# Tail of the selected branch: where the gated weights, the block choice, the key tiles and the projection weights stand

## The chip, the cores and the metric

One core of a Trainium2 chip runs the whole step in one launch. Its engines run beside each other, each through its own list of instructions in order: TensorE (PE in the profile; PEld is its weight load), VectorE (DVE), ScalarE (ACT), GpSimd (POOL) and SyncE (SP). Two engines issue transfers here: SP for ordinary ones, POOL for the gathers by index. The metric is the time of one execution on the device in microseconds (us), lower is better.

## The reference

One decoder layer for a prompt of 1024 tokens and for 8 samples that each add one token to a past of 4096. Two groups of heads work on the same normalised input: sparse attention (NSA: a compressed, a selected and a window branch) and a state space layer (S5) with a gated unit behind it. Their outputs are normalised, joined and projected; memory attention and a SwiGLU block follow. What bears on the change, cut:

```python
# samples: choose 64-token blocks by the weights of the compressed branch, then attend to them
ps = p.sum(3).reshape(B, S, G, nbs, CMP_PER_SEL).sum(-1)
_, idx = lax.top_k(score, min(N_SEL, nbs))
kv_past = pool_r[layer, phys, jp % bpp, :, :, gi, :]      # gathered from the paged cache
o_s = sel_attention(q, kv, idx, valid, qpos, table)
# S5: gated unit behind the states
g = jax.nn.gelu(y)
out = g * jax.nn.sigmoid(g @ glu_w.astype(f32) + glu_b.astype(f32))
# both groups, normalised, through one projection
m = jnp.concatenate([rmsnorm(o_nsa, grp_g[:NSA_WIDTH]), rmsnorm(o_ssm, grp_g[NSA_WIDTH:])], axis=-1)
return m @ w_out
```

## The kernel before

All in float32. The order of work on every engine is written out by hand: each engine's block runs through the same lists, and semaphores tie them together. PSUM is four slots of two banks, handed out in the fixed order of `psum_plan` (L185 on): a product may open its slot only when the one four places ahead of it has been copied out (`open_`, `read_out`, `free`).

*The attention loop* goes over 136 units (`attention_units`): for each of 8 token tiles one unit for the compressed branch and then, for each of 8 heads, one with all keys so far and one with the window. In unit a, TensorE makes the scores of unit a, the transposes of unit a-2 and the value products of unit a-3. Between them, at the units that `BETWEEN` (L98 to L100) names, stands the samples' compressed branch: 32 lines of the past are gathered, weighted and summed ("sT", units 3 to 96), projected ("sP", b = 0 to 7), then scores ("sc"), their softmax and the sums by block ("sps", "scT"), the values and the choice by two rounds of eight maxima on VectorE ("sov", "ix1"), and the row numbers of the chosen lines ("ix2"). Token tile 6 is units 102 to 118, token tile 7 is 119 to 135.

*The gathers.* With the row numbers there, POOL fetches 16 lots of lines of the selected cache (`gather`, L1568): number n for sample n//2 and key head n%2, each 120 lines of 8 KB and one new row of 1 KB. They go through a ring of three buffers (`gring`). Gather n (n of 3 and more) waits until key tile n-3 has been transposed on TensorE ("gT", n-3) and values n-3 have been copied on VectorE (`selected_values`, L2667, the instruction at L2671).

*The tail* follows the loop. TensorE takes the list `TAIL` (L124 to L128): "glu" m is the gated unit's product for 128 of 512 columns (24 matmuls), "n0" i the transposes of the attention output of token tile i, "gT" n key tile n, "wT", "wS", "wP", "wO", "wU" the samples' window branch, "ss" 0 and 1 the sums of squares over the gated unit's output (they need all four gated tiles squared on ScalarE), "halves" the split of the attention output into a rounded part and a rest on ScalarE, and "gS" the selected scores, taken in three pieces. ScalarE first makes eight squares of the attention output (`output_square`) and then follows `TAIL` too: it copies the key tiles out of PSUM, makes sigmoids for "glu", roots for "ss". VectorE has an order of its own (L2676 to L2760): values 0 to 2, the scales of the outputs, the biases, output copies (`output_features`), the gated units, values, the window softmax; behind "ss" three reciprocals (L2735), four subtractions for the rests, four state features (L2744), the first weight half (`weights_lo(0)`), and then the selected softmax. Behind that come value products ("gP", "gO", "gU"), the samples' output and the output projection, whose weights are split in a rounded part (`weights_hi`, ScalarE) and a rest (`weights_lo`, VectorE).

*SP's stream* (L671 to L749) loads weight tiles into a ring of four: input projection, memory, then four tiles of the gated unit (`first_glu`), eight of the output projection (`first_wo`), and so on. At `first_glu` it waits for the scores of the last unit; behind the first two gated tiles come 16 transfers for the samples' window, then the other two; output tile m follows when gated product m is done.

## Time and profile before

| | |
|---|---|
| median of 3 runs | 2094.05 us (2092.49 to 2099.48) |
| the profiled execution | 2088.38 us, span 2086.6 us |
| TensorE busy in the span | 1895.2 us (91%) |
| VectorE, ScalarE, POOL busy | 961.9 (46%), 653.4 (31%), 142.0 us (7%) |
| mean granted TensorE clock | 0.946 of full speed |
| DMA | 151.77 MB, mean 73 GB/s |

A row of the timeline gives the start in us from the span's start, the length, engine, line, operation, what it writes and reads with its shape, and the number of instructions merged; in brackets stands the idle time before it and what ended that. Lines are often those of helpers (L762 every matmul, L766 every transpose, L1630 every activation, L2164 every two-operand operation of VectorE), and "A" is one large region that holds most tiles, so a step is known by its shape and place. PEclk is the granted TensorE clock, 1.00 being 2.4 GHz and 0.50 being 1.2 GHz. A window's DMA share can go a little above 1, since a packet counts where it starts.

### The profile page before, as it was taken

The page shows a single profiled execution, that of the slowest core. Times are in us where ns is not written, and L with a number is a line of the kernel's source. Part 1 is how long each engine was busy: PE and PEld are TensorE (multiplying, and loading weights), DVE is VectorE, ACT ScalarE, POOL GpSimd, SP SyncE. Part 2 cuts the span into 40 slices and gives each one's busy share as a digit, 9 for nine tenths or more (in the row PEclk, how much of TensorE's full clock was granted, in tenths as well). Part 3 has the DMA queues.
Part 4 walks back from the last instruction along what each step waited for, and adds up shares of the span by engine and source line. Part 5 has one row for each costly group of instructions (what it writes and reads, how often), then busy time and mean ns, then how long its engine had stood idle before and what let it go on. Part 6 is the DMA issues. An engine that isn't in the chain of part 4 may idle for free. (4 is left out here: it accounts for less than half of the span.)

```text
span 2086.6 us, 29362 instructions
## 1 busy us (share of the span) xinstructions
PE 1895.2 (91%) x11796; PEld 1662.3 (80%) x11796; DVE 961.9 (46%) x2328; ACT 653.4 (31%) x1262; POOL 142.0 (7%) x211
## 2 busy tenths in 40 slices
PE   6799999677899999867989799899999999999996
PEld 5486556476889998647976668899999999999996
DVE  6936980466777765442240826323232323232325
ACT  4022211733455665542250446111111111111122
POOL 2000110301111000120010400000000000000000
PEclk9899999868999999988989999999999999999997
DMA  6050020424433002971320401111111111111102
GB/s 167 27 174 6 31 83 34 134 101 132 132 122 114 19 2 62 230 165 44 128 81 30 132 1 46 54 43 49 43 49 43 49 45 50 50 47 46 46 16 82
DMA packets 126845, 151.77 MB, mean 73 GB/s; under 512 B 12896, under 2 KB 110352, under 8 KB 120536
## 3 DMA queue, kind: packets, MB, share of 16 engines
q1 hardware_dynamic: 110648, 72.33, 12.1%
q0 software_dynamic: 14336, 72.24, 11.5%
q10 hardware_dynamic: 1728, 5.34, 0.7%
q8 instruction: 95, 1.56, 0.3%
q14 instruction: 38, 0.31, 0.0%
HBM read 141.75 MB, written 12.32 MB: 74 GB/s over the span
## 5 line engine op out<-in xcount | busy, mean ns | idle before, releaser
L762 PE MATMUL PS<-A 128*128 128x64 f32 (+13 forms) x3568 | 640.3, 349 | 23.3 <-issue 15.4
L762 PEld LDWEIGHTS PS<-A 128*128 128x128 f32 (+4 forms) x3568 | 465.1, 184 | 179.9 <-issue 83.1
L1630 ACT ACTIVATE A<-PS 128x256 f32<-128x256 f32 (+18 forms) x397 | 213.4, 551 | 488.3 <-PE PS L762 327.1
L766 PE MATMUL PS<-ident,A 128*128 128x128 f32 (+6 forms) x1466 | 222.3, 293 | 78.1 <-ACT A L1630 25.0
L2164 DVE TENSOR_TENSOR A<-A 128x16 f32<-128x16 f32 (+14 forms) x288 | 215.4, 755 | 122.3 <-ACTq L1975 59.1
L766 PEld LDWEIGHTS PS<-ident,A 128*128 128x128 f32 (+6 forms) x1466 | 176.8, 146 | 110.4 <-DVE A L2164 21.0
L762 PE MATMUL PS<-hH,wL 128*128 128x384 f32 (+1 forms) x1056 | 226.4, 320 | 1.2 <-DVE hL L2164 1.2
L762 PE MATMUL PS<-hH,wH 128*128 128x384 f32 (+1 forms) x1056 | 226.1, 319 | 0.0
L762 PE MATMUL PS<-hL,wH 128*128 128x384 f32 (+1 forms) x1056 | 225.7, 319 | 0.0
L2164 DVE TENSOR_TENSOR wL<-wRaw,wH 128x1024 fp32r<-128x1024 f32 (+2 forms) x76 | 82.2, 1082 | 205.3 <-ACT wH L1630 205.2
L762 PEld LDWEIGHTS PS<-hH,wL 128*128 128x128 f32 x1056 | 171.2, 188 | 2.6 <-issue 1.3
L762 PEld LDWEIGHTS PS<-hH,wH 128*128 128x128 f32 x1056 | 171.7, 188 | 0.0
L762 PEld LDWEIGHTS PS<-hL,wH 128*128 128x128 f32 x1056 | 171.1, 188 | 0.0
L1630 ACT ACTIVATE A<-A,st 128x640 f32<-128x640 f32 (+9 forms) x149 | 116.2, 781 | 72.1 <-DVE st L2603 69.0
L2164 DVE TENSOR_TENSOR A<-A,PS 128x768 f32<-128x768 f32 (+2 forms) x136 | 82.4, 640 | 118.1 <-PE PS L762 115.5
L1630 ACT ACTIVATE wH<-wRaw 128x1024 fp32r<-128x1024 f32 (+2 forms) x76 | 71.7, 943 | 189.4 <-PE PS L762 189.4
L762 PE MATMUL PS<-gH,wL 128*128 128x384 f32 x528 | 114.2, 325 | 8.0 <-DVE A L2987 4.9
L762 PE MATMUL PS<-gH,wH 128*128 128x384 f32 x528 | 111.6, 320 | 0.0
L762 PE MATMUL PS<-gL,wH 128*128 128x384 f32 x528 | 111.3, 319 | 0.0
L2164 DVE TENSOR_TENSOR gRaw<-gRaw,PS 128x768 f32<-128x768 f32 (+1 forms) x44 | 28.5, 688 | 177.7 <-PE PS L762 177.7
L770 PE MATMUL PS<-ident,A 128*128 128x128 f32 x512 | 77.2, 315 | 33.1 <-DVE A L2164 32.9
L770 PEld LDWEIGHTS PS<-ident,A 128*128 128x128 f32 x512 | 68.6, 164 | 37.6 <-DVE A L2164 37.4
(283 smaller groups left out, 1932.9 us busy)
## 6 DMA issues: line engine op xcount, KB each, us to landing
wRaw<-in_ffn_wi SPq DMA_DIRECT2D x44, 512.0 KB, 3.9
wRaw<-in_ffn_wo SPq DMA_DIRECT2D x28, 384.0 KB, 3.1
A<-in_cache_mem_kv POOLq DMA_DIRECT2D x16, 512.0 KB, 4.0
A<-in_x_prompt SPq DMA_DIRECT2D x8, 512.0 KB, 7.1
A<-in_w_in SPq DMA_DIRECT2D x8, 512.0 KB, 9.9
A<-in_xkv SPq DMA_DIRECT2D x8, 512.0 KB, 4.0
A<-bias_by_distance POOLq DMA_DIRECT2D x8, 512.0 KB, 3.9
A<-out SPq DMA_DIRECT2D x16, 256.0 KB, 5.1
```

The lines of the kernel that those rows point to most:

```text
L762: return nc.tensor.matmul(out, lhsT=lhsT, rhs=rhs, start=start, stop=stop, skip_group_check=True)
L766: return nc.tensor.transpose(out, in_, ident[b:b + n, b:b + n])
L770: return nc.tensor.matmul(out, lhsT=in_, rhs=ident[:, :], is_transpose=True, start=start, stop=stop, skip_group_check=True)
L1630: return a_.activation(out, in_, func, **kw)
L2164: return v.tensor_tensor(out, a, b, op)
```

## The change

1. The eight "sP" stand at units 99 to 106, one in each unit; before at 99, 101, ... 113. The choice follows at units 109, 111, 114 and 117; before at 122, 124, 127 and 130.
2. The gated unit's weights leave SP's ring and get a place of their own (`gluW`). SP issues their four transfers as soon as "sov" is done, ahead of its wait for the last scores; TensorE waits for all four at each gated product.
3. In `TAIL` the key tiles 0 to 2 stand ahead of gated product 0, and key tiles 8 to 12 ahead of the sums of squares, key tile 13 right behind them. VectorE copies values 8 to 12 ahead of the reciprocals, 13 and 14 between them, and 15 behind the four subtractions.
4. The 16 window transfers follow on SP directly behind the last scores. The first four tiles of the output projection wait for key tile 9 in place of the four gated products.
5. On VectorE the state features and the first weight half stand behind the first half of the selected softmax (one feature) and behind its second half (three and the weight half); before, all stood ahead of it.

```diff
--- before.py
+++ after.py
@@ -96,8 +96,10 @@
 SUMS_AT = 2
 LINE_AT = {SUMS_AT + 3 * n: n for n in range(4 * DB)}
 BETWEEN = {a + 1: [("sT", n)] for a, n in LINE_AT.items()}
-BETWEEN.update({SUMS_AT + 3 * 4 * DB + 1 + 2 * b: [("sP", b)] for b in range(DB)})
-BETWEEN.update({122: ["sc"], 124: ["sps", "scT"], 127: ["sov", "ix1"], 130: ["ix2"]})
+LAST_SUM = SUMS_AT + 3 * 4 * DB
+BETWEEN.update({LAST_SUM + 1 + b: [("sP", b)] for b in range(DB)})
+BETWEEN.update({LAST_SUM + DB + n: keys for n, keys in
+                ((3, ["sc"]), (5, ["sps", "scT"]), (8, ["sov", "ix1"]), (11, ["ix2"]))})
 
 
 def ffn_items():
@@ -121,10 +123,10 @@
 
 
 
-TAIL = [("glu", 0), ("gT", 0), ("gT", 1), ("gT", 2)] + [("n0", i) for i in range(4)]
+TAIL = [("gT", 0), ("gT", 1), ("gT", 2), ("glu", 0)] + [("n0", i) for i in range(4)]
 TAIL += [("glu", 1), ("gT", 3)] + [("n0", i) for i in range(4, NT)]
 TAIL += [("wT", b) for b in range(DB)] + [("gT", 4), "wS", ("gT", 5), ("glu", 2), "wP", ("gT", 6), "wO", ("gT", 7), ("glu", 3)]
-TAIL += ["wU", ("gT", 8), ("gT", 9), ("ss", 0), ("ss", 1), "halves"] + [("gT", n) for n in range(10, 14)]
+TAIL += ["wU"] + [("gT", n) for n in range(8, 13)] + [("ss", 0), ("ss", 1), ("gT", 13), "halves"]
 TAIL += [("gS", 0, 2), ("gT", 14), ("gS", 2, 3), ("gT", 15), ("gS", 3, 4)]
 SELECTED = ["gP", "gO", "gU", "oT0", "oT1"]
 
@@ -371,6 +373,7 @@
         wU = at(28800, 2 * P)
         gU = at(8224, 2 * P)
         oF = at(0, 4, TC)
+        gluW = [at(2048 + 512 * m, 4, P) for m in range(4)]
         junkR = at(26720, D)
         scr = at(42400, 512)
         junk2 = at(29792, D)
@@ -512,6 +515,7 @@
         s5_built = sem("s5_built")
         s5_states = sem("s5_states")
         hs_ready = sem("hs_ready")
+        glu_in = sem("glu_in")
         rows_early = sem("rows_early")
         rows_late = sem("rows_late")
         u_moved = sem("u_moved")
@@ -621,11 +625,6 @@
         first_q = len(stream)
         for m in range(4):
             weights_in(m)
-        first_glu = len(stream)
-        for m in range(2):
-            stream.append((glu_w[0][:, m * P:(m + 1) * P], 4, ("glu", m, 1)))
-        for m in range(2, 4):
-            stream.append((glu_w[0][:, m * P:(m + 1) * P], 4, ("glu", m, 1)))
         first_wo = len(stream)
         for m in range(8):
             stream.append((wo_[:, m * P:(m + 1) * P], KD, ("wo", m, 1)))
@@ -724,24 +723,28 @@
                 if it - NS in split_number:
 
                     sp.wait_ge(w_lo, split_number[it - NS] + 1)
-                elif it == first_glu:
+                elif it == first_wo:
 
                     sp.wait_ge(rows_saved, 64)
                     for b in range(DB):
                         sp.dma_start(bass.AP(s_kv_win.tensor, b * WIN * 256, [[256, WIN - 1], [1, 256]]),
                                      bass.AP(cache_kv_win.tensor, (b * WIN + 1) * 256, [[256, WIN - 1], [1, 256]])).then_inc(win_stored, 16)
                     sp.dma_start(bass.AP(s_kv_win.tensor, (WIN - 1) * 256, [[WIN * 256, DB], [1, 256]]), win_row).then_inc(win_stored, 16)
+                    full(sp, "sov")
+                    for m in range(4):
+                        sp.dma_start(gluW[m], glu_w[0][:, m * P:(m + 1) * P].rearrange("(k p) n -> p k n", p=P)).then_inc(glu_in, 16)
                     full(sp, ("SC", len(AT) - 1))
-                elif it >= NS and not first_glu < it < first_glu + NS:
+                elif it >= NS and not first_wo < it < first_wo + NS:
 
                     full(sp, stream[it - NS][2])
-                if it == first_glu + 2:
+                if it == first_wo:
 
                     sp.wait_ge(win_stored, 16 * (DB + 1))
                     for b in range(DB):
                         rows = s_kv_win[0, b].rearrange("(p r) c g d -> p r c (g d)", r=4)
                         sp.dma_start(wK[:, b], rows[:, :, 0]).then_inc(nbuf_in, 16)
                         sp.dma_start(wV[:, b], rows[:, :, 1]).then_inc(nbuf_in, 16)
+                    full(sp, ("gT", 9))
                 cols_ = src.shape[1]
                 ring_slot = wRaw[:, it % NS] if it in split_number else wring[:, it % NS].rearrange("p k n -> p (k n)")
                 sp.dma_start(ring_slot[:, 0:kt * cols_]
@@ -776,7 +779,7 @@
                 pe.wait_ge(w_loaded[it % NS], 16 * (it // NS + 1))
                 return wring[:, it % NS]
 
-            def dense(stage, tiles, kts, rhs):
+            def dense(stage, tiles, kts, rhs, weights=None):
 
                 for m in tiles:
                     a, b = (stage, m, 0), (stage, m, 1)
@@ -785,7 +788,7 @@
                     outs = [chunked(a)[:, 0], chunked(a)[:, 1], chunked(b)[:, 0]]
                     k, last = 0, sum(kts) - 1
                     for n, kt in enumerate(kts):
-                        w = next_weights()
+                        w = weights if weights is not None else next_weights()
                         for kk in range(kt):
                             r = rhs(k)
                             for c in range(3):
@@ -1085,7 +1088,8 @@
             def sample_tail(key):
 
                 if key[0] == "glu":
-                    dense("glu", [key[1]], [4], lambda k: yF[:, k])
+                    pe.wait_ge(glu_in, 64)
+                    dense("glu", [key[1]], [4], lambda k: yF[:, k], gluW[key[1]])
                 elif key[0] == "n0":
                     output_transposes(key[1])
                 elif key[0] == "gT":
@@ -2726,33 +2730,37 @@
             selected_values(6)
             selected_values(7)
             gated_units(3)
-            for n in (8, 9):
+            for n in range(8, 13):
                 selected_values(n)
             read_out(dve, ("ss", 0))
             read_out(dve, ("ss", 1))
             for c in range(3):
                 columns = RS[:, c * CH:min(TC, (c + 1) * CH)]
                 own.step(v.reciprocal(columns, columns))
-                selected_values(10 + c)
+                if c < 2:
+                    selected_values(13 + c)
             for k in range(4):
                 dve.wait_ge(m_hi, 1 + k)
                 own.step(tt(mAL[:, k, 0:T].rearrange("p (i t) -> p i t", t=P), oNT[:, :, k],
                             mH[k][:, 0:T].rearrange("p (i t) -> p i t", t=P), ALU.subtract))
-            selected_values(13)
+            selected_values(15)
             own.settle()
-            for k in range(4):
+
+            def state_features(k):
+
                 v.scalar_tensor_tensor(mRaw[1 + k], oF[:, k], cols[:, 52 + k:53 + k], RS, ALU.mult, ALU.mult)\
                     .then_inc(m_ready, 1)
-                if k == 1:
-                    selected_values(14)
-            weights_lo(0)
-            selected_values(15)
+
             full(dve, "gS")
             two = lambda x: x.rearrange("p (a c) -> p a c", a=2)
             flatS = Ps[0:64].rearrange("p a c -> p (a c)")
             softmax_in(two(flatS), two(slot("gS")[0:64])[:, :, 0:4 * SK],
                        two(sbias[0:64].rearrange("p a c -> p (a c)")), "gS")
+            state_features(0)
             softmax_out(3, flatS).then_inc(pw_ready, 1)
+            for k in range(1, 4):
+                state_features(k)
+            weights_lo(0)
 
             def state_lo(k):
```

## Rows read from the trace of the kernel before

**Rows 1.** the page, its first line: the span of the profiled execution

```profile
span 2086.6 us, 29362 instructions
```

**Rows 2.** windows (us; busy and count of PE, PEld, DVE, ACT, POOL; PEclk, DMA share, GB/s)

```profile
700.00:785.00 85.00, 84.83 (x703) 80.79 (x703) 53.89 (x225) 54.38 (x112) 0.00 (x0) 1.00 0.01 2
785.00:812.00 27.00, 24.65 (x155) 22.36 (x155) 15.93 (x66) 12.27 (x25) 0.00 (x0) 0.81 0.00 1
838.00:961.00 123.00, 87.53 (x724) 59.17 (x723) 53.35 (x101) 59.64 (x91) 21.63 (x27) 0.86 0.76 168
...
855.00:862.00 7.00, 6.21 (x12) 3.75 (x13) 3.36 (x6) 0.00 (x0) 0.00 (x0) 0.53 1.10 229
...
903.00:910.00 7.00, 6.84 (x12) 3.85 (x13) 0.00 (x0) 1.39 (x2) 0.53 (x1) 0.55 0.97 207
```

**Rows 3.** timeline of PE, 780 to 962 us (columns: start, us, instruction, [idle before])

```profile
834.97 10.01 PE L762 MATMUL PS<-A 128*128 128x64 f32 x50
...
855.79 10.02 PE L762 MATMUL PS<-A 128*128 128x384 f32 x24 [2.35 <-DVE oNT L2164]
...
878.30 7.11 PE L762 MATMUL PS<-A 128*128 128x384 f32 x24
...
903.16 10.24 PE L762 MATMUL PS<-A,ones 128*128 128x384 f32 x24 [4.31 <-ACT A L1630]
...
926.18 1.82 PE L766 MATMUL PS<-ident,A 121*64 121x121 f32 x8 [10.29 <-DMA A<-new_selected_row]
```

**Rows 4.** timeline of ACT, the same stretch

```profile
846.95 0.29 ACT L1630 ACTIVATE st<-st,eps_c 128x1 f32<-128x1 f32 x1
...
849.72 2.95 ACT L1630 ACTIVATE A<-PS 64x968 f32<-64x968 f32 x3
...
902.04 1.06 ACT L1630 ACTIVATE A<-A 128x1032 f32<-128x1032 f32 x1
...
913.82 3.88 ACT L1630 ACTIVATE mAH<-oNT 128x1024 fp32r<-128x1024 f32 x4
```

**Rows 5.** timeline of DVE, the tail from 860 us

```profile
867.11 2.48 DVE L2164 TENSOR_TENSOR oNT<-PS,cols 128x512 f32<-128x512 f32 x4 [8.75 <-PE PS L766]
...
914.02 2.55 DVE L2735 RECIPROCAL A<-A 128x384 f32<-128x384 f32 x1 [14.62 <-ACT A L1630]
...
921.60 4.61 DVE L2164 TENSOR_TENSOR mAL<-oNT,mAH 128x1024 fp32r<-128x1024 f32 x4
...
926.50 2.49 DVE L2744 SCALAR_TENSOR_TENSOR mS<-A,cols 128x1032 f32<-128x1032 f32 x2
...
933.85 1.22 DVE L2164 TENSOR_TENSOR wLm<-wRaw,wHm 128x1024 fp32r<-128x1024 f32 x1
...
938.84 1.16 DVE L2462 CUSTOM_DVE_ANT_0 A<-PS,A 64x968 f32<-64x968 f32 x1 [3.44 <-PE PS L762]
...
941.45 0.15 DVE L2471 TENSOR_SCALAR st<-st 64x1 f32<-64x1 f32 x1 [1.26 <-ACT A L1630]
...
953.13 1.87 DVE L2164 TENSOR_TENSOR A<-PS,gates 8x512 f32<-8x512 f32 x3 [10.59 <-PE PS L766]
```

**Rows 6.** timeline of POOL, 660 to 962 us: issues of gathers 3, 11 and 12

```profile
846.10 1.04 POOL L1571 DMA_INDIRECT A<-in_cache_kv_sel,line  x1 [22.47 <-PE PS L766]
...
900.11 1.01 POOL L1571 DMA_INDIRECT A<-in_cache_kv_sel,line  x1 [7.72 <-DVE A L2671]
...
901.98 1.00 POOL L1571 DMA_INDIRECT A<-in_cache_kv_sel,line  x1 [0.30 <-issue]
```

**Rows 7.** DMA issues (us to landing last): gather 12, then gather 13 alone

```profile
A<-in_cache_kv_sel,line POOLq DMA_INDIRECT x1, 11.0
...
A<-in_cache_kv_sel,line POOLq DMA_INDIRECT x1, 7.4
```

**Rows 8.** DMA, 822.5 to 830 us in total; then the gathers' queue, 852.5 to 862.5

```profile
DMA packets 300, 1.67 MB, mean 222 GB/s; under 512 B 98, under 2 KB 98, under 8 KB 98
...
q0 software_dynamic: 333, 1.81, 82.8%
```

## The prediction

> **What bounds the kernel now.** I read the page first, then TensorE's timeline of the stretch that the change touches, then the other engines there, then the DMA. The profiled execution lasted 2088.38 us, its span 2086.6 us [rows 1], and the median of the three runs is 2094.05 us. I add my sum to the profiled execution and carry the same difference over to the median, which is 5.7 us higher.
>
> The change works on two places: the end of the attention loop (785 to 838 us) and the tail behind it (838 to 961 us), where the eight samples fetch their chosen cache lines. In the loop TensorE is the bound: it is busy all the time, at full clock, and the DMA engines are idle; only where the blocks are chosen does it lose time, at a mean clock of 0.81 [rows 2]. In the tail it is busy 87.5 of 123 us, and the DMA share is 0.76 [rows 2]. The timeline says which waits end last there [rows 3]. TensorE waits 2.35 us before the gated product 1, 4.31 us before the sums of squares at 903.16 (for ScalarE, which squares the last gated tile), and 10.29 us, until 926.18, for a gathered line: key tile 13. That last wait is the one the change aims at. Gather 13 was issued late because the copy that frees its buffer, of values 10, stands on VectorE behind the first of three reciprocals, which began only at 914.02 [rows 5]. From the last score product VectorE starts the softmax of the selected branch at 938.84 [rows 5], and everything up to the output projection hangs on that instant. So the question is: when can that softmax start after the change?
>
> **The change part by part.**
>
> *Choice of blocks 13 units earlier.* The spacing of its four steps stays the same (3, 2, 3 and 3 units apart), and so does the work. The stall moves from token tile 7 to token tile 6. Its size before: 27 us at clock 0.81 is 5.1 us lost, and 2.35 us of 27 is idle [rows 2], together 7.5 us. I take it as equal in the new place, cost 0; bounds half as long and half as long again, -3.7 to +3.7 us. The eight "sP" products stand in every unit now and not in every second, the same eight. The first three gathers and the gated weights then fall into a stretch where the DMA engines are idle [rows 2], so they are hidden. SP waits for "sov" before it issues the gated weights; behind it on SP stand only the window loads, which wait for the last scores anyway. Without that cover the four transfers would cost TensorE a wait at the gated product 0.
>
> *Key tiles 0 to 2 ahead of gated product 0.* TensorE can transpose them at 837.9 us (the row from 834.97 ends at 844.98, and the gated product in it takes 7.11 us at full clock [rows 3]). Gathers 3 to 5 then go out at about 839 instead of 846.10 us [rows 6], 7 us earlier. But three of the four PSUM slots are now taken, and gated product 0 needs two. The first comes free when ScalarE has copied key tile 0 out, and ScalarE stands in its eight squares until 847.24; a copy is 2.95/3 = 0.98 us [rows 4]. So product 0 starts at 848.2, after an idle stretch, where before it ran straight behind the loop. Product 1 ran at 10.02 us after 2.35 us of idling, at half clock (mean clock 0.53 in 855 to 862 [rows 2, 3]); I take that for product 0 now: end 858.3. Two transposes and two of VectorE's copies out of them (2.48 us for four [rows 5]) later, product 1 starts at 860.0 and, with TensorE busy and the clock back, takes 7.11: end 867.1 against 865.8. Step: **+1.3 us**. Bounds: product 0 at full clock, -1.6; both slow, +4.2.
>
> *From there to key tile 9* the order is as before and TensorE is the limit (gated product 2 runs without a wait [rows 3]). Gathers 3 to 5 land earlier, but their key tiles keep their places behind product 1, the window's transposes and the window scores, so gathers 6 to 8, which need those buffers, go out no earlier: the 7 us are not carried on. Everything keeps the +1.3.
>
> *Key tiles 10 to 12 and values 10 to 12 ahead of the sums of squares.* Gather 11 goes out at 900.11 + 1.3 = 901.4 and gather 12 at 903.3 [rows 6]. Before, the sums of squares stood ahead of those tiles. Now they wait for gather 12, and the last square, on ScalarE, stands behind the copy of key tile 12. An undisturbed gather lands 7.4 us after issue [rows 7]; of that, 983 KB (120 lines of 8 KB) at 1.67 MB in 7.5 us (0.222 MB/us, gathers alone [rows 8]) are 4.4 us, so 3.0 us are fixed. Right behind key tile 9, at 900, SP now sends four projection tiles of 512 KB. In 852.5 to 862.5, where both queues had work, the gathers moved 1.81 MB in 10 us, 82.8% of the engines' time [rows 8]: 0.181 MB/us, 5.4 us a gather. Gather 11 lands at 901.4 + 3.0 + 5.4 = 909.8, gather 12 at 915.3. Bounds: the 11.0 us from issue that gather 12 took before [rows 7] gives 914.3; an equal split is a rival below. Then the transposes of key tile 12 at low clock 1.8 us (as at 926.18 [rows 3]), the copy 1.0, the last square 1.06 [rows 4]: the sums of squares start at 919.2, not at 903.16, **16.0 us later**.
>
> Which share of the DMA engines a gather keeps beside the projection tiles is where the Trainium skill speaks against the change. DMA: Bandwidth & Descriptors, section Queues, rings and completion order, says that each engine takes the queues in turn, a packet at a time, which read as equal turns of equal packets would halve the gathers' rate. The rows [rows 8] show no halving, the gathers keeping four fifths, and the text sets packets at several descriptors each, so that packet sizes decide; the equal split is the slower rival below.
>
> *What the sums of squares drive.* From their start to the end of the last subtraction (921.60 + 4.61 [rows 5]) VectorE took 926.21 - 903.16 = 23.05 us, three copies of values among it; now there are two within and one behind, the same. So it is free for the softmax at 919.2 + 23.1 = 942.3. ScalarE's four halves (3.88 us [rows 4]) come 2 us later in this stretch, behind key tile 13, but VectorE reaches the subtractions 7.8 us after they begin. The other way into the softmax, the scores: the sums end at 919.2 + 10.2 = 929.4 [rows 3], key tile 13 and its copy 931.4, halves 935.3, one weight tile 1.0, two copies 2.0, the last scores 1.8: 940.1. VectorE is last, by 2 us; gathers 13 to 15 go out at 905, 911 and 918 and have landed by 932. The wait of 10.29 us thus goes, and the reciprocals take its place.
>
> *State features and the first weight half behind the softmax.* This takes 2 x 2.49 + 1.2 = 6.2 us off VectorE ahead of it. One feature (1.25 us) falls into the 1.26 us in which VectorE waits for the exponential, three features and the weight half (5.0 us) into the 10.59 us before 953.13 [rows 5]. Cost 0; if the covers were gone, +1.2 and +5.0.
>
> **Sum:** 942.3 - 938.84 = **+3.5 us**, 2091.9 us by the profiled execution, 2097.5 us by the median.
>
> **The rivals.**
>
> *Slower: the projection tiles take an equal share (2102.7 us).* For it: SP's four tiles, 2.1 MB, are all queued at 900, where before each waited for a gated product of its own. Against it: the gathers' share of 82.8% [rows 8]. From 904.4 the gathers 11 and 12 need 8.8 us of all engines and the tiles still 1.6 MB / 0.222 = 7.2 us. At halves the tiles are through at 918.8, the gathers at 918.8 + 1.6 = 920.4 instead of 915.3: +5.1, total +8.6 us. It decides from a gather share below about two thirds (+6.3 us in all). A longer stall in the loop (+3.7) gives nearly the same, 2101.2 us.
>
> *Faster: the clock holds and the choice is cheaper (2086.9 us).* Product 0 at full clock takes 2.9 us off. The sums of squares took 10.24 us after 4.31 us of idling, where as many matmuls take 7.11 at full clock: 3.1 us off, if key tiles 10 to 12 keep TensorE awake. Gather 12 by the bound of before is 1.0 off, and half the stall in the loop 3.7: 3.5 - 10.7 = -7.2 us. For it: token tile 6 has 896 keys where tile 7 has 1024, so VectorE's other work beside the choice is shorter there. Against it: the clock was 0.55 in 903 to 910 after a shorter pause than will stand there now [rows 2], and without the gain in the loop it is -3.5 us, no difference that shows.
>
> *The change does not do what its order says:* gathers 3 to 5 sooner, but nothing behind them sooner. That is part of my forecast, not a case of its own.
>
> **How the numbers follow.** Chances: forecast 0.58, slower rival 0.28, faster rival 0.14. About 0.3%, 6.3 us, is what a measurement of this kernel can tell from no change. The forecast's own bounds (-2.9 - 1.0 to +2.9 about +3.5, and some of the loop's 3.7) reach from 2093 to 2102 us, nearly all within 0.3%; most of the slower rival is above, most of the faster one between -7 and -3. Faster 0.11, same 0.56, slower 0.33. The range takes in both rivals' times and a little of the loop's bound beyond the slower one: 2087 to 2105 us.
>
> **What would show it.** Right: gathers 3 to 5 at about 839 to 843; gated product 0 at 848 after a pause; gathers 6 to 8 within 2 us of before; the sums of squares only after gather 12, near 919; no 10 us wait for key tile 13; the selected softmax near 942, started by VectorE's own queue. Wrong: sums of squares before 912, gathers 6 to 8 much earlier, or a loop whose end moves by over 3 us.

## The result, and the profile after

The changed kernel takes 2107.84 us, the median of 8 runs (2098.33 to 2108.80), against 2094.01 (2089.97 to 2099.48, 8 runs) before. The ratio over all runs is 1.0052, with a 95% interval of 1.0037 to 1.0067: slower by some 11 us (the means of the eight runs, 2105.4 and 2094.3, are 11.0 apart; the medians are further apart, since the changed kernel's runs lie in two groups, of which below). A later set of 7 runs gave 1.0060, 1.0037 to 1.0083. By that ratio the time is 2094.05 x 1.0052 = 2104.9 us, at the very edge of the range of the prediction (2087 to 2105 us); the median by itself, 2107.84, is above it. The forecast was slower by 3.5 us, too little to show; what came is three times that, and clear of the noise.

The profiled execution lasted 2100.98 us, 12.6 more than the one before. The line of the page that answers to [rows 1]:

```profile
span 2099.2 us, 29363 instructions
```

TensorE's timeline of the changed kernel's tail (columns as in [rows 3]; the lines of helpers have moved by 3 or 4, so L765 is the old L762). The loop ends where the first row begins, at 844.37:

```profile
844.37 2.65 PE L769 MATMUL PS<-ident,A 121*64 121x121 f32 x24
...
854.80 9.90 PE L765 MATMUL PS<-A 128*128 128x384 f32 x24 [7.78 <-ACT A L1634]
...
866.67 7.18 PE L765 MATMUL PS<-A 128*128 128x384 f32 x24 [0.23 <-DVE oNT L2168]
...
910.42 1.82 PE L769 MATMUL PS<-ident,A 121*64 121x121 f32 x8 [4.04 <-DMA A<-new_selected_row]
...
919.83 1.82 PE L769 MATMUL PS<-ident,A 121*64 121x121 f32 x8 [7.60 <-DMA A<-new_selected_row]
...
925.02 1.82 PE L769 MATMUL PS<-ident,A 121*64 121x121 f32 x8 [3.37 <-DMA A<-new_selected_row]
...
928.86 8.73 PE L765 MATMUL PS<-A,ones 128*128 128x384 f32 x24 [2.01 <-ACT A L1634]
...
973.02 1.20 PE L765 MATMUL PS<-mAH,wLm 128*128 128x384 f32 x3 [0.93 <-DVE mAL L2168]
```

The wait of 10.29 us for key tile 13 [rows 3] is gone. In its place stand waits for the gathers of key tiles 10, 11 and 12 (4.04, 7.60 and 3.37 us, together 15.0), all ahead of the sums of squares, which thus start 84.5 us behind the loop's end, where it was 65.3 before (903.16 - 837.87 [rows 3]).

VectorE's timeline of the changed kernel behind them, to be held against [rows 5]:

```profile
938.21 2.55 DVE L2739 RECIPROCAL A<-A 128x384 f32<-128x384 f32 x1 [12.78 <-ACT A L1634]
...
945.39 4.56 DVE L2168 TENSOR_TENSOR mAL<-oNT,mAH 128x1024 fp32r<-128x1024 f32 x4
...
950.21 1.15 DVE L2466 CUSTOM_DVE_ANT_0 A<-PS,A 64x968 f32<-64x968 f32 x1
...
951.47 1.27 DVE L2751 SCALAR_TENSOR_TENSOR mS<-A,cols 128x1032 f32<-128x1032 f32 x1
...
964.99 1.87 DVE L2168 TENSOR_TENSOR A<-PS,gates 8x512 f32<-8x512 f32 x3 [6.35 <-PE PS L769]
```

The softmax of the selected branch (950.21) has no idle time ahead of it: VectorE's own queue starts it, 105.8 us behind the loop's end, where it was 101.0: **4.9 us later**. Where the 12.6 us of this pair of profiles are: 4.9 from the loop's end to the softmax, 0.5 from there to the output projection (22.8 us against 961.16 - 938.84 = 22.3), 0.7 behind it, and 6.5 ahead of the loop's end (844.37 against 837.87). Those 6.5 lie in code that is the same in both kernels, from 417 us to the first sP product: 303.0 us at a clock of 0.85 in the changed kernel, 295.7 us at 0.89 before. The windows of the changed kernel (columns as in [rows 2]), up to the first sP product and from there to the last score product, some 7.5 us ahead of the loop's end:

```profile
416.70:719.70 303.00, 265.60 (x1892) 248.06 (x1893) 209.89 (x761) 133.70 (x339) 33.26 (x35) 0.85 0.32 107
719.70:836.90 117.20, 115.17 (x896) 108.64 (x896) 71.15 (x299) 70.53 (x140) 4.69 (x6) 0.96 0.16 35
```

The same two stretches before:

```profile
417.10:712.80 295.70, 256.59 (x1893) 238.94 (x1893) 209.72 (x761) 133.94 (x339) 33.26 (x35) 0.89 0.33 109
712.80:830.30 117.50, 115.15 (x895) 108.19 (x895) 71.12 (x299) 70.18 (x140) 4.70 (x6) 0.96 0.09 21
```

The second row of each holds the whole choice of blocks. By these two profiles the choice costs the same early and late (117.2 and 117.5 us). So one pair of profiles explains about 5 of 11 us, and shows a difference elsewhere that the change can hardly have made. The experiments had to say what the rest is.

### The profile page after: what moved, and what is told of

Its sections match the earlier page's. It is cut to its first block and busy times, and to the rows that moved or that the text cites. A ratio compares the mean times of both kernels' runs of the same rounds, so it can differ in the third digit from the quotient of the medians.

```text
span 2099.2 us, 29363 instructions
## 1 busy us (share of the span) xinstructions
PE 1906.6 (91%) x11796; PEld 1675.1 (80%) x11796; DVE 962.0 (46%) x2328; ACT 653.7 (31%) x1262; POOL 142.0 (7%) x211
## 5 line engine op out<-in xcount | busy, mean ns | idle before, releaser
L765 PE MATMUL PS<-A 128*128 128x64 f32 (+14 forms) x3568 | 641.9, 347 | 26.2 <-issue 13.6
L765 PEld LDWEIGHTS PS<-A 128*128 128x128 f32 (+4 forms) x3568 | 467.2, 183 | 182.6 <-issue 87.5
L1634 ACT ACTIVATE A<-PS 128x640 f32<-128x640 f32 (+17 forms) x397 | 213.6, 551 | 498.6 <-PE PS L765 325.4
L769 PE MATMUL PS<-ident,A 128*128 128x128 f32 (+6 forms) x1466 | 227.9, 299 | 80.9 <-ACT A L1634 21.3
L769 PEld LDWEIGHTS PS<-ident,A 128*128 128x128 f32 (+6 forms) x1466 | 180.8, 150 | 113.2 <-DVE A L2168 20.8
L765 PE MATMUL PS<-hH,wL 128*128 128x384 f32 (+1 forms) x1056 | 226.5, 320 | 1.2 <-DVE hL L2168 1.2
L765 PE MATMUL PS<-hH,wH 128*128 128x384 f32 (+1 forms) x1056 | 226.2, 320 | 0.0
L765 PE MATMUL PS<-hL,wH 128*128 128x384 f32 (+1 forms) x1056 | 225.8, 319 | 0.0
L765 PEld LDWEIGHTS PS<-hH,wL 128*128 128x128 f32 x1056 | 171.2, 188 | 2.6 <-issue 1.3
L765 PEld LDWEIGHTS PS<-hH,wH 128*128 128x128 f32 x1056 | 171.8, 188 | 0.0
L765 PEld LDWEIGHTS PS<-hL,wH 128*128 128x128 f32 x1056 | 171.2, 188 | 0.0
L1634 ACT ACTIVATE A<-A,st 128x640 f32<-128x640 f32 (+9 forms) x149 | 116.2, 781 | 71.9 <-DVE st L2607 66.8
L765 PE MATMUL PS<-gH,wL 128*128 128x384 f32 x528 | 114.2, 325 | 8.0 <-DVE A L2995 4.9
L773 PE MATMUL PS<-ident,A 128*128 128x128 f32 x512 | 82.6, 329 | 32.1 <-DVE A L2168 31.9
L765 PE MATMUL PS<-gH,wH 128*128 128x384 f32 x528 | 111.7, 320 | 0.0
L765 PE MATMUL PS<-gL,wH 128*128 128x384 f32 x528 | 111.4, 319 | 0.0
L773 PEld LDWEIGHTS PS<-ident,A 128*128 128x128 f32 x512 | 73.7, 172 | 36.5 <-DVE A L2168 36.3
```

The lines of the kernel that those rows point to most:

```text
L765: return nc.tensor.matmul(out, lhsT=lhsT, rhs=rhs, start=start, stop=stop, skip_group_check=True)
L769: return nc.tensor.transpose(out, in_, ident[b:b + n, b:b + n])
L773: return nc.tensor.matmul(out, lhsT=in_, rhs=ident[:, :], is_transpose=True, start=start, stop=stop, skip_group_check=True)
L1634: return a_.activation(out, in_, func, **kw)
```

## The experiments

Two theories for the missing part: the earlier choice costs something that this one profile doesn't show; or all of it is the tail. The table gives for each kernel the profiled time, the stretch from first sP to last score with the time in it at the low clock (summed over finer windows), how far behind the last score the sums of squares and the selected softmax start, and the timed ratio to before. The starts are counted from bounds rounded to 0.1 us.

| kernel | profiled us | sP to last score (low clock), us | to sums | to softmax | ratio, 95% |
|---|---|---|---|---|---|
| before | 2088.38 | 117.5 (10.2) | 72.9 | 108.5 | 1 |
| after | 2100.98 | 117.2 (10.2) | 92.0 | 113.3 | 1.0052, 1.0037 to 1.0067 |
| after, again | 2108.79 | 127.5 (30.7) | 90.3 | 113.2 | 1.0060, 1.0037 to 1.0083 |
| e1, choice early alone | 2095.25 | 125.7 (27.3) | 69.3 | 104.6 | 1.0029, 1.0013 to 1.0044 |
| e2, sums first | 2107.30 | 127.6 (30.7) | 72.6 | 108.4 | 1.0021, 1.0007 to 1.0035 |
| e3, projection weights later | 2105.06 | 123.1 (17.1) | 88.8 | 111.6 | 1.0036, 1.0024 to 1.0048 |
| e5, tail alone | 2100.03 | 117.7 (10.2) | 89.8 | 111.1 | 1.0025, 1.0012 to 1.0038 |
| e6, e1 with the choice split | 2096.16 | 117.8 (10.2) | 72.0 | 107.3 | 0.9991, 0.9979 to 1.0003 |
| e7, dense sP alone | 2097.66 | 120.6 (13.7) | 73.4 | 109.9 | 1.0005, 0.9992 to 1.0019 |
| v1, key tile 10 only | 2092.56 | 115.9 (0.0) | 77.4 | 106.5 | 0.9976, 0.9962 to 0.9990 |
| v2, tail mended, choice late | 2084.70 | 117.6 (10.2) | 74.3 | 101.2 | 0.9969, 0.9955 to 0.9983 |
| v3, v2 with the choice split | 2086.47 | 117.5 (10.2) | 74.2 | 101.2 | 0.9969, 0.9957 to 0.9981 |
| e8, tail mended, choice early and split | 2089.56 | 119.4 (13.7) | 73.4 | 102.1 | 0.9967, 0.9951 to 0.9983 |

**e1: the loop's part of the change alone, put into the kernel before.**

```diff
-BETWEEN.update({SUMS_AT + 3 * 4 * DB + 1 + 2 * b: [("sP", b)] for b in range(DB)})
-BETWEEN.update({122: ["sc"], 124: ["sps", "scT"], 127: ["sov", "ix1"], 130: ["ix2"]})
+LAST_SUM = SUMS_AT + 3 * 4 * DB
+BETWEEN.update({LAST_SUM + 1 + b: [("sP", b)] for b in range(DB)})
+BETWEEN.update({LAST_SUM + DB + n: keys for n, keys in
+                ((3, ["sc"]), (5, ["sps", "scT"]), (8, ["sov", "ix1"]), (11, ["ix2"]))})
```

> The kernel before with only the choice of blocks and the eight sP products moved 13 units earlier; nothing else of the change. Theory (the loss sits in the tail, where the sums of squares wait for gather 12): the stall of the choice only moves, so the loop ends within 2 us of before (837.9 us in the profile before, apart from where the clock is low ahead of unit 99) and the time is that of before within 3 us. Rival (part of the 10 us is lost in the loop): 4 us or more above before.

2100.42 us, ratio 1.0029 (1.0013 to 1.0044): +6.1 us. The rival was right. The profile says how: 125.7 us from first sP to last score, 8.2 more than before, TensorE busy for 123.0 of them, and a clock of 0.89 in place of 0.96. One profile is one execution, but the mean granted clock is on record for every timed execution: 0.9379 on average over the 12 of e1, against 0.9429 over the 32 of before that were timed beside them. The window of e1 for that stretch:

```profile
716.10:841.80 125.70, 123.01 (x896) 115.95 (x896) 71.21 (x299) 70.54 (x140) 4.72 (x6) 0.89 0.12 25
```

**e5: the counterpart, the changed kernel with the old places of the choice.**

```diff
-LAST_SUM = SUMS_AT + 3 * 4 * DB
-BETWEEN.update({LAST_SUM + 1 + b: [("sP", b)] for b in range(DB)})
-BETWEEN.update({LAST_SUM + DB + n: keys for n, keys in
-                ((3, ["sc"]), (5, ["sps", "scT"]), (8, ["sov", "ix1"]), (11, ["ix2"]))})
+BETWEEN.update({SUMS_AT + 3 * 4 * DB + 1 + 2 * b: [("sP", b)] for b in range(DB)})
+BETWEEN.update({122: ["sc"], 124: ["sps", "scT"], 127: ["sov", "ix1"], 130: ["ix2"]})
```

> The changed kernel with one part undone: the choice stands at units 122 to 130 again and the sP products in every second unit. Theory (after the first four runs: the early choice costs about 6 us because TensorE stays at the low clock for longer behind it, and the tail costs about 5): from the first sP product to the last score 115 to 118 us, 4 to 8 us faster than the changed kernel, 3 to 5 us above before. Rival (the early choice cost its 6 us by chance of the clock in those runs): within 2 us of the changed kernel.

2100.03 us, ratio 1.0025 (1.0012 to 1.0038): +5.2 us, which is the tail's part. Its own profile shows 2.6 us of it at the softmax (111.1 against 108.5), the low end of that interval; half of the way to the changed kernel's 113.3 is the clock, gated product 0 taking 8.76 us here and 9.90 there. The two parts together, 0.29% and 0.25%, make 0.54%, the whole of the change (0.52 and 0.60%): they add within their intervals of some 0.15% each, and no third part is needed.

**The changed kernel once more**, for the clock in the loop, and to see whether the 6.5 us ahead of the choice come again.

> The changed kernel once more, for a second profile and for times beside the others. Theory: 8 to 12 us above before; from the first sP product to the last score 117 to 128 us, and if over 122 then with 15 us or more of low clock there; the selected softmax 112 to 114 us after the last score. Rival (the first profile's extra low clock ahead of unit 99 belongs to the change): low clock between the first score and the first sP product 85 us or more again.

2104.46 us (7 runs, 2101.81 to 2110.30, three of them above 2108). From 417 us to the first sP the low clock stood for 81 us, where it was 88.6 in the first profile of this kernel and 65.5 before. The ten kernels of the table whose code there is also the same had 70 to 81; that includes e6 (81.4), which is timed as before and has no room for it. So that stretch varies from execution to execution; that the change sets it is not shown. Behind it this profile differs from the first one of the same kernel: 127.5 us at a clock of 0.88 where the first had 117.2 at 0.96. The stretch from the pauses of the choice on, in windows of the first profile:

```profile
760.00:770.00 10.00, 9.06 (x37) 8.10 (x38) 7.72 (x32) 2.36 (x7) 0.00 (x0) 0.56 0.01 2
770.00:780.00 10.00, 10.00 (x77) 9.62 (x76) 5.16 (x22) 5.67 (x11) 0.00 (x0) 0.92 0.22 59
780.00:790.00 10.00, 10.00 (x92) 9.54 (x91) 6.09 (x26) 5.78 (x12) 3.39 (x5) 1.00 0.40 99
```

And of the second:

```profile
760.00:770.00 10.00, 8.55 (x40) 7.55 (x41) 7.97 (x33) 2.44 (x6) 0.00 (x0) 0.61 0.01 2
770.00:780.00 10.00, 10.00 (x48) 9.81 (x47) 2.58 (x13) 3.28 (x6) 0.00 (x0) 0.50 0.00 1
780.00:790.00 10.00, 10.00 (x44) 9.38 (x43) 3.16 (x13) 4.33 (x10) 0.00 (x0) 0.50 0.37 107
790.00:800.00 10.00, 10.00 (x77) 9.38 (x78) 5.14 (x22) 3.66 (x8) 3.63 (x5) 0.85 0.26 56
```

Both lose about 1 to 1.5 us of TensorE time in the first window, at the choice. Then one is back at full clock by about 772, and the other, with TensorE busy in the whole of 770 to 790, runs 48 and 44 matmuls in 10 us at 1.2 GHz where the first runs 77 and 92. That is where the loop's cost shows, and it differs between two executions of one kernel. The eight runs of the changed kernel lie at 2098 to 2102 (three) and 2107 to 2109 (five), about 8 us apart; about 20 us more at half clock would be about 10 us lost (an estimate). The first profile is of the lower group and the second, at 2108.79, of the height of the upper one; that all eight part by this stretch is not shown, since only one of them has a trace. Five profiles have the choice early and unsplit: 10.2, 30.7, 27.3, 30.7 and 17.1 us at the low clock, mean 23.2. The eight others have 0 to 13.7, mean 9.8. The difference of 13.4 us at half clock is 6.7 us of time, as an estimate; e1 measured 6.1.

**e7: only the sP products in every unit, choice at its old units.**

```diff
-BETWEEN.update({SUMS_AT + 3 * 4 * DB + 1 + 2 * b: [("sP", b)] for b in range(DB)})
+LAST_SUM = SUMS_AT + 3 * 4 * DB
+BETWEEN.update({LAST_SUM + 1 + b: [("sP", b)] for b in range(DB)})
```

> The kernel before with only the eight sP products in every unit (99 to 106) and the choice at its old units. Theory (the choice's place in token tile 6 costs, not the denser sP): 116 to 118 us from the first sP product to the last score, low clock there 0 to 10 us, the time of before within 2 us. Rival (the denser sP costs): 3 us or more above before.

2093.54 us, ratio 1.0005 (0.9992 to 1.0019): no difference, as expected, though its one profile had 120.6 us with 13.7 at the low clock, a little above what was expected. Over its 12 executions the mean clock is 0.9417, that of before beside them 0.9416. The interval alone leaves room for up to 4 us, but e6 and e8 below have the dense products too and cost nothing: the cost of e1 is the place of the choice.

**e6: e1, with the choice in smaller pieces.** The exponential and its scaling go one unit ahead of the sums by block, the row numbers' first step one unit behind the maxima, so that VectorE and ScalarE hold TensorE up for less at a time. Excerpt, against e1:

```diff
-                ((3, ["sc"]), (5, ["sps", "scT"]), (8, ["sov", "ix1"]), (11, ["ix2"]))})
+                ((3, ["sc"]), (4, ["ex"]), (5, ["sps", "scT"]), (6, ["ph"]), (8, ["sov", "ix1"]), (11, ["ix2"]))})
...
-                elif key == "sps":
+                elif key == "ex":
                     softmax_rows(1, pw_raw, pw_exp, Pc[0:64], 64)
...
```

> The kernel before with the choice early (as in e1) and its work spread over more units: the exponential and VectorE's scaling one unit ahead of the sums by block, the row numbers one unit behind the eight maxima. Theory (the pause of 2.0 us before the sums by block and the stall on VectorE behind it send TensorE to the low clock): the pause is gone, the low clock between the first sP product and the last score is under 7 us where e1 had 27, and the time is 4 to 7 us under e1, at or below before. Rival (the low clock comes with the place in token tile 6, not with the pause): low clock of 10 us or more again, and the time of e1 within 2 us.

2092.81 us, ratio 0.9991 (0.9979 to 1.0003): 8 us under e1 (2100.42), so splitting takes the loop's cost away, and the clock's loss with it: the mean over its 12 executions is 0.9428, that of before beside them 0.9429. The window of e6 from first sP to last score:

```profile
720.80:838.60 117.80, 115.26 (x896) 108.86 (x895) 71.01 (x299) 70.38 (x140) 4.70 (x6) 0.96 0.12 26
```

But the reason that I gave, a shorter pause, isn't what the trace shows, and the low clock lasts 10.2 us and not under 7. After again has pauses of 2.02 and 1.08 us at the choice, and e6 still has one of 2.54 us, in another place. TensorE's timeline of after again, at the choice:

```profile
760.37 0.43 PE L765 MATMUL PS<-A,same 64*64 64x128 f32 x2 [2.02 <-DVE A L2477]
...
767.95 1.73 PE L769 MATMUL PS<-ident,A 128*128 128x128 f32 x7 [1.08 <-DVE st L2607]
```

And of e6:

```profile
769.35 0.74 PE L768 MATMUL PS<-ident,A 128*128 128x128 f32 x5 [2.54 <-DVE st L2606]
```

A pause of that length is thus not enough by itself to bring the long stretch at the low clock. Nor is it in v1 below, which has the choice unsplit at its old units: pauses of 2.24 and 2.84 us there, and no low clock in the whole stretch. What in the splitting takes it away, and why the unsplit choice doesn't bring it in token tile 7, stays open.

**e2: the changed kernel with the sums of squares back ahead of key tiles 10 to 12.** Values 10 to 12 return between the reciprocals; the state features stay behind the softmax. Excerpt:

```diff
-TAIL += ["wU"] + [("gT", n) for n in range(8, 13)] + [("ss", 0), ("ss", 1), ("gT", 13), "halves"]
+TAIL += ["wU", ("gT", 8), ("gT", 9), ("ss", 0), ("ss", 1), "halves"] + [("gT", n) for n in range(10, 14)]
...
-            for n in range(8, 13):
+            for n in (8, 9):
```

> The changed kernel with one part undone: the sums of squares stand ahead of key tiles 10 to 12 again, and values 10 to 12 between the reciprocals; the rest of the change stays. Theory: the sums start about 67 us after the loop's end (65.3 before, 84.5 changed), gather 13 goes out near 81 us after it, and the selected softmax starts 100 to 102 us after the loop's end as before (101.0), against 105.8 changed: 4 to 5 us faster than the changed kernel. Rival (the projection weights beside the gathers cost the time, whatever the order): the softmax starts no earlier than 104 us after the loop's end.

2099.95 us, ratio 1.0021 (1.0007 to 1.0035). The softmax starts 108.4 us behind the last score, 4.9 less than in the changed kernel and the same as before (108.5). VectorE's timeline has it waiting for the scores again, 4.43 us:

```profile
953.12 1.16 DVE L2466 CUSTOM_DVE_ANT_0 A<-PS,A 64x968 f32<-64x968 f32 x1 [4.43 <-PE PS L765]
```

In these profiles the key tiles ahead of the sums cost all of the 4.9 us at the softmax, and the rest of the new tail is neither better nor worse than the old one.

**e3: projection weights behind key tile 12 and not 9.**

```diff
-                    full(sp, ("gT", 9))
+                    full(sp, ("gT", 12))
```

> The changed kernel with the first four projection tiles behind key tile 12 in place of key tile 9, so that gathers 11 and 12 have the DMA engines to themselves. Theory: gather 11 lands 7.5 to 8 us after issue instead of 12.3, gather 12 about 10.5 instead of 15.7, the sums of squares and the softmax start 4 to 5 us earlier, and the time falls by that against the changed kernel, to about before. Rival (the weights are not what delays gather 11): both land as late as in the changed kernel.

2102.09 us, ratio 1.0036 (1.0024 to 1.0048). Without SP's tiles beside them gathers 11 and 12 land 8.0 and 11.0 us after issue, where the changed kernel has 10.1 and 13.3 (columns: what, issue, count, us to landing). The DMA issues of the changed kernel:

```profile
A<-in_cache_kv_sel,line POOLq DMA_INDIRECT x1, 10.1
...
A<-in_cache_kv_sel,line POOLq DMA_INDIRECT x1, 13.3
```

And of e3:

```profile
A<-in_cache_kv_sel,line POOLq DMA_INDIRECT x1, 8.0
...
A<-in_cache_kv_sel,line POOLq DMA_INDIRECT x1, 11.0
```

TensorE's timeline of e3, with key tiles 11 and 12 and the sums:

```profile
920.73 1.82 PE L769 MATMUL PS<-ident,A 121*64 121x121 f32 x8 [5.35 <-DMA A<-new_selected_row]
...
926.09 1.82 PE L769 MATMUL PS<-ident,A 121*64 121x121 f32 x8 [3.54 <-DMA A<-new_selected_row]
...
929.92 10.20 PE L765 MATMUL PS<-A,ones 128*128 128x384 f32 x24 [2.01 <-ACT A L1634]
```

The sums come 3.2 us earlier (88.8 against 92.0) but the softmax only 1.7, less than I expected: the sums themselves took 10.20 us here and 8.73 in the changed kernel's profile, and that difference of clock is the other 1.5. The collision with SP's tiles is real, 3.2 us at the sums, but without it the softmax still starts 3.1 us later than before (111.6 against 108.5), since the sums stand behind those gathers at all.

**v1: into the kernel before, key tile 10 alone ahead of the sums, values 8 to 11 ahead of the reciprocals, and state features behind the softmax.** ScalarE's last square goes ahead of key tile 10's copy. Excerpt:

```diff
-TAIL += ["wU", ("gT", 8), ("gT", 9), ("ss", 0), ("ss", 1), "halves"] + [("gT", n) for n in range(10, 14)]
+TAIL += ["wU", ("gT", 8), ("gT", 9), ("gT", 10), ("ss", 0), ("ss", 1), "halves"] + [("gT", n) for n in range(11, 14)]
...
-                if key == ("ss", 0):
+                if key == ("gT", 10):
                     act.wait_ge(oF_ready, 4)
```

> The kernel before, its loop, loads and weights untouched; in the tail key tile 10 alone stands ahead of the sums of squares (with the last square ahead of its copy on ScalarE), values 10 and 11 ahead of the reciprocals and 12 behind the first, and the state features and first weight half behind the softmax. Theory: gather 13 goes out near 904 instead of 917.7, gathers 13 to 15 land by 927 instead of 934, the sums of squares start where they did (within 1.5 us), and the selected softmax starts 6 to 7.5 us earlier than 938.84: 4 to 8 us faster than before. Rival (VectorE's own queue of reciprocals and subtractions is then last): not more than 2 us faster.

2089.47 us, ratio 0.9976 (0.9962 to 0.9990): faster by 5.0 us. But the softmax comes only 2.0 us earlier in its profile, where I expected 6 to 7.5, and the sums start 4.5 us later than before (77.4 against 72.9), where I expected no change. Its TensorE timeline has a wait of 4.05 us, 0.48 before, for the samples' window rows, which SP's old order brings late, and the transposes behind it take 6.89 us, 4.54 before:

```profile
870.93 6.89 PE L766 MATMUL PS<-ident,A 128*128 128x128 f32 x40 [4.05 <-DMA A<-out]
```

**v2: v1 with the transfers of the changed kernel** (gated weights in a place of their own, window rows straight behind the last scores), the choice at its old units, gated product 0 first, and the projection weights behind key tile 4. Excerpt, against the changed kernel:

```diff
-TAIL = [("gT", 0), ("gT", 1), ("gT", 2), ("glu", 0)] + [("n0", i) for i in range(4)]
+TAIL = [("glu", 0), ("gT", 0), ("gT", 1), ("gT", 2)] + [("n0", i) for i in range(4)]
...
-                    full(sp, ("gT", 9))
+                    full(sp, ("gT", 4))
```

> The choice where it stood before, the gated weights loaded in the loop, product 0 first, key tile 10 alone ahead of the sums of squares, the first projection weights behind key tile 4. Theory: the window's rows land before product 1 ends, so no wait for them (4.05 us in v1, 0.48 before), gathers 11 and 12 have the DMA engines alone and land 7.5 and 10.5 us after issue, and the selected softmax starts 101 to 104 us after the last score (108.5 before, 106.5 in v1): 5 to 9 us faster than before. Rival (program order on TensorE sets the middle of the tail anyway): as v1, 3 to 5 us faster.

2087.22 us, ratio 0.9969 (0.9955 to 0.9983): 6.5 us faster than before, and ahead of both kernels. The wait for the window rows is gone, gathers 11 and 12 land after 7.6 and 10.3 us, and the softmax starts 101.2 us behind the last score, 7.3 less than before. VectorE's timeline of v2, where the last score ends at 833.2:

```profile
934.36 1.16 DVE L2464 CUSTOM_DVE_ANT_0 A<-PS,A 64x968 f32<-64x968 f32 x1 [4.71 <-PE PS L763]
```

**v3: v2 with the choice split as in e6, at the old units (123 "ex", 125 "ph").** The further lines are those of e6.

```diff
-BETWEEN.update({122: ["sc"], 124: ["sps", "scT"], 127: ["sov", "ix1"], 130: ["ix2"]})
+BETWEEN.update({122: ["sc"], 123: ["ex"], 124: ["sps", "scT"], 125: ["ph"], 127: ["sov", "ix1"], 130: ["ix2"]})
```

> As v2_tail, and the choice spread over more units as in e6, at its old place. Theory: no pause before the sums by block, no or one short low-clock stretch behind the choice; 2 to 6 us faster than v2_tail. Rival (at the old place the low clock behind the choice costs little, 0 to 10 us of it seen so far): within 2 us of v2_tail.

2086.55 us, ratio 0.9969 (0.9957 to 0.9981): the same as v2 (2087.22), not the 2 to 6 us faster that I expected. At the late units there is nothing for the splitting to mend.

**e8: v3 with the choice early and split.**

```diff
-BETWEEN.update({SUMS_AT + 3 * 4 * DB + 1 + 2 * b: [("sP", b)] for b in range(DB)})
-BETWEEN.update({122: ["sc"], 123: ["ex"], 124: ["sps", "scT"], 125: ["ph"], 127: ["sov", "ix1"], 130: ["ix2"]})
+LAST_SUM = SUMS_AT + 3 * 4 * DB
+BETWEEN.update({LAST_SUM + 1 + b: [("sP", b)] for b in range(DB)})
+BETWEEN.update({LAST_SUM + DB + n: keys for n, keys in
+                ((3, ["sc"]), (4, ["ex"]), (5, ["sps", "scT"]), (6, ["ph"]), (8, ["sov", "ix1"]), (11, ["ix2"]))})
```

> The changed kernel with both costs mended and its other parts kept: the choice early but spread over more units (e6), and the tail of v2_tail. Theory (the loss of the change is the sum of the low clock behind the early choice and of the sums of squares behind gather 12): the time of v2_tail and v3_tail_split within 2 us, 5 to 8 us faster than before. Rival (an early choice costs something in any form): 3 us or more above v2_tail.

2087.98 us, ratio 0.9967 (0.9951 to 0.9983): as v2 and v3. With both costs mended the early choice costs nothing that these runs can tell, and it gains nothing either.

## Where the prediction was right and where it was wrong, step by step

Times are counted from the loop's end, 837.87 before and 844.37 after, as the steps were.

- *Choice of blocks 13 units earlier, "cost 0; bounds ... -3.7 to +3.7 us".* **This step failed.** e1 measured +6.1 us (+0.13 to +0.44%), outside the bounds for all but the low end. I took the stall's size from one row of before (27 us at 0.81 [rows 2]) and moved it as it was. The idle time did move nearly unchanged: from first sP to last score TensorE idles 2.4 us before, 2.0 in the changed kernel and 2.7 in e1. The low clock behind it did not: it lasts about 10 us in some executions and about 30 in others, with TensorE busy. My own sign of being wrong, a loop whose end moves by over 3 us, showed at once (6.5 us), but in this pair of profiles it came from the stretch ahead of the edit.
- *Key tiles 0 to 2 ahead of gated product 0, +1.3 us.* Right in every piece. Product 0 starts at +10.4 after 7.78 us of idling, on ScalarE, and takes 9.90, so at the low clock (forecast +10.3 and 10); product 1 starts at +22.3 and takes 7.18 (forecast +22.1 and 7.11). Gathers 6 to 8 carry nothing on: gather 6 goes out at 874.99, +30.6, and so 1.5 us later than before (+29.1).
- *Gathers 11 and 12.* Gather 11 goes out at +63.1 (forecast +63.5), gather 12 at +65.0. TensorE reads their key tiles at +75.5 and +80.65, where I had +71.9 and +77.4: **3.5 and 3.2 us late.** POOL's timeline with the two issues:

```profile
907.48 1.01 POOL L1575 DMA_INDIRECT A<-in_cache_kv_sel,line  x1 [7.74 <-DVE A L2675]
...
909.34 0.99 POOL L1575 DMA_INDIRECT A<-in_cache_kv_sel,line  x1 [0.30 <-issue]
```

**This step failed too, in two terms.** The lines landed 10.1 and 13.3 us after issue (shown with e3), at +73.2 and +78.3, so 1.3 and 0.9 us later than forecast. The larger part is a term that I put at nothing: a key tile needs the one new row of 1 KB as well, whose transfer POOL issues behind the lines, and TensorE's waits all end with it (`new_selected_row`). It came some 2.3 us behind the lines in both cases. In e3, without SP's tiles beside it, it came 1.1 and 1.6 us behind them (issued at 911.59 and 913.46, landed 8.0 and 11.0 us later, read at 920.73 and 926.09).

The DMA queues in the two stretches behind (columns: packets, MB, share of the 16 engines), 907.5 to 912.5 and then 912.5 to 922.5:

```profile
q1 hardware_dynamic: 2071, 1.04, 85.5%
q0 software_dynamic: 64, 0.26, 23.6%
...
q0 software_dynamic: 330, 1.93, 89.0%
q1 hardware_dynamic: 421, 0.21, 14.5%
```

In the first 5 us SP's tiles have 85.5% of the engines and the gathers get 0.26 MB through; then the gathers have 89.0%. So the share I used, 82.8% [rows 8], holds once the gathers run. What I left out there is the start: gather 11's first line moved 3.8 us after issue, where it took 1.7 in e3, and from 909 to 911 SP's tiles had the engines to themselves. The slower rival's equal split is not what happened, at no time in these windows; the equal turns that I weighed from the Trainium skill (DMA: Bandwidth & Descriptors, section Queues, rings and completion order) don't show here as equal shares. Turns packet by packet, as that section has them, would fit the later stretch if the trace's packets are those of the section, since the gathers' are 5.8 KB on average there (1.93 MB by 330) and SP's 0.5 KB (0.21 by 421). The late start doesn't follow from it.
- *The sums of squares.* At +84.5 (forecast +81.3), late by the gathers' 3.2.
- *From the sums to VectorE's free instant, 23.05 us.* It took 950.21 - 928.86 = 21.35, 1.7 less: the sums ran in 8.73 us in place of 10.24, partly at the full clock, as the faster rival had it. VectorE comes last, as forecast. That the tail's sum comes out near the forecast is in part luck, two misses of opposite sign: +105.8 - 101.0 = **+4.9 against +3.5**, the difference being 3.2 late less 1.7 early.
- *State features and weight half behind the softmax, cost 0.* Right: one feature stands in the wait for the exponential (951.47), and 6.35 us of idling still stand ahead of 964.99.
- *The wait for key tile 13.* Gone, as forecast, and worth nothing, as forecast: the sums of squares wait for the gathers in its place, and e2 shows what that order costs at the softmax, 4.9 us.

Put together: of +3.5 us forecast for the tail, 4.9 came in the profile and 5.2 in the timed runs of e5; of 0 for the loop, 6.1 came in e1. The slower rival's time (2102.7 us) is near the measured 2105 (2094.01 x 1.0052), but not by its mechanism. The neighbour that I named with it, "a longer stall in the loop (+3.7)", is the one that decided, with nearly twice the price, and by the clock rather than the stall. That the range just takes in the measured time is mostly luck: I had drawn it out for the equal split, with a little of the loop's bound beyond.

## What to carry to other kernels

In this kernel a stall that moved kept its idle time, not its clock: price a moved pause by how long TensorE may stay at 1.2 GHz behind it, and read that from several executions, since one profile of each (117.2 and 117.5 us here) can show no difference where the timed runs have 6 us. A wait for a late transfer is not removed by putting its consumer earlier in the list: it moves ahead of whatever stood behind, and here that was the sums of squares and VectorE's whole chain. And a consumer waits for its last transfer: here a row of 1 KB behind lines of 8 KB. Putting only the first of those tiles (key tile 10) ahead of the sums, with the window's and the projection's transfers issued earlier, gave 6.5 us where the change lost 11.

## What the runs showed of the hardware

- One kernel, two executions: behind the pauses of the choice TensorE came back to the full clock by about 772 us in one and by about 793 in the other, while it was busy without a gap (10.00 of 10 us, clock 0.50, twice). Low clock of 10.2 and of 30.7 us, and run times about 8 us apart.
- A pause of 2.54 us (e6) brought 10.2 us of it, pauses of 2.02 and 1.08 us (after again) 30.7, pauses of 2.24 and 2.84 us (v1) none. The length of the pause doesn't tell them apart.
- With the choice early and unsplit the mean granted clock of all executions is lower: 0.9379 over 12 (e1) against 0.9429 over 32 of before; with it early and split it isn't (e6, 0.9428 against 0.9429).
- Two queues on the same engines shared neither equally nor steadily: SP's tiles had 85.5% in the first 5 us, in which gather 11 began 3.8 us after issue and not 1.7 (e3), the gathers 89.0% in the 10 us behind. A gather alone landed 7.4 us after issue [rows 7]; gather 11 took 7.6 in v2, 8.0 in e3, and 10.1 right behind SP's four tiles.
